# Routing of a PEER layer: the key-table multiplies move from GpSimd to VectorE

## The chip, the cores and the metric

One core of a Trainium2 chip runs the whole program. The metric is device time in microseconds (us); the figure of the kernel before is the median of three runs.

## The reference

The program is one decoder layer: a projection, RWKV-7 time mixing beside dilated window attention, an output projection, and then a feed-forward part that picks single-neuron experts by product keys. The change lies in that picking ("routing"):

```python
q = jnp.einsum('bsd,dq->bsq', x, w_q).reshape(b, s, PEER_HEADS, 2, PEER_SUBKEY_DIM)
scores = jnp.einsum('bshcq,ckq->bshck', q.astype(f32), sub_keys.astype(f32))
top_s, top_i = lax.top_k(scores, PEER_TOPK)
cand_s = (top_s[..., 0, :, None] + top_s[..., 1, None, :]).reshape(b, s, PEER_HEADS, PEER_TOPK * PEER_TOPK)
cand_i = (top_i[..., 0, :, None] * PEER_N_KEYS + top_i[..., 1, None, :]).reshape(b, s, PEER_HEADS, PEER_TOPK * PEER_TOPK)
best_s, pos = lax.top_k(cand_s, PEER_TOPK)
expert = jnp.take_along_axis(cand_i, pos, axis=-1)
gate = jax.nn.softmax(best_s, axis=-1).astype(x.dtype)
```

There are 512 tokens, 8 heads, 2 x 128 keys of 128 numbers, and the best 16 of each. `take_along_axis` is what this change is about: the row and the column of each chosen expert are looked up by the position of the candidate.

## The kernel before, in words

Five stages follow each other, with a barrier of all engines between them: projection and attention, preparation of the scan, scan, output projection (`finish`), routing (`route`), experts (`experts`). Only `route` is touched.

**TensorE** works in `route` through 45 tiles (`ROUTE_TILES`, the first one was done in `finish`), each of 24 matmuls in three passes (high part by high part, low by high, high by low): 16 query tiles ("q", 512 columns) and 29 hidden tiles that belong to the experts ("h", 384 columns). After the two query tiles of a head it multiplies them by the keys (`scores`, line 1752). Ahead of the last tile it turns the finished tables (`turn_tables`, line 1761), for which it waits on the semaphore `s_keys` that VectorE raises.

**ScalarE** makes the high part of each weight tile (line 1722), takes each finished tile out of PSUM (lines 1705, 1709) and takes the scores of a head out of PSUM (`take_scores`, line 1695). There are two buffers for scores, so `take_scores(h)` waits on `s_top` until VectorE is done with head h-2. At step 39 of 0 to 47 it waits on `s_sub` and computes the exponentials of the gates (line 1729). All this stands in one queue, in this order: high part of tile i, then tile i-1 out of PSUM, then scores.

**GpSimd** makes the low part of each weight tile (line 1675: raw minus high, 1,024 numbers a partition). TensorE can't begin a tile without it. Three weight buffers (`SPL`) lie between. Between low parts, from tiles 12, 21 and 30 on, it runs `weigh` (line 1671).

**VectorE** picks: for each head `max`, `max_index` and `match_replace` over the scores, then four additions that form 64 candidates of top scores (`cand`, line 1857), then the best 16 of these (their last instructions stand on line 1870). After each second head (pair m = 0 to 3) it runs `mark(m)`: it turns the 16 positions of 8 head-and-token groups into two tables of marks, `wide[0]` (line 1806, is_ge) and `wide[1]` (line 1828, is_equal), 2,048 numbers a partition each. The tables must then be multiplied by the steps of the row keys (`delta`) and by the column keys (`keyf`), and added up over 16 (`add_up`, line 1833), which gives the row and the column of each expert. The multiplying is done by GpSimd for pairs 0 to 2 (`weigh`, in 8 quarters of 512 numbers a pair), and the adding up for pair m-1 by VectorE ahead of `mark(m)`, after waiting on `s_mul`. For the last pair VectorE multiplies by itself (line 1887) and adds up at once. The order of every engine is written out by hand.

Of the kernel before, what the change touches and what calls it, by code (L numbers as in the profile page):

```python
# [25 lines left out]
ALU = mybir.AluOpType  # L26
# [18 lines left out]
TOPK = 16  # L45
# [136 lines left out]
def bc(ap, axis, n):  # L182

    ap = ap.unsqueeze(axis)
    shape = list(ap.shape)
    shape[axis] = n
    return ap.to_broadcast(shape)
# [1411 lines left out]
def route(nc, S, dram):  # L1599
# [4 lines left out]
    NM = PH // 2  # L1604
    TH = 2 * TT
# [8 lines left out]
    with ExitStack() as ctx:  # L1614
        def sb(name, shape, dt=F32):
            return ctx.enter_context(nc.sbuf_tensor(name, shape, dt))
# [19 lines left out]
        keyf = sb("key_table", [P, 2, TH, TOPK])  # L1636
        delta = sb("row_steps", [P, TH, TOPK])
        wide = [S.wout_raw[:, 2 * w:2 * w + 2, :].rearrange("p a (x b) -> p (a x) b", b=TOPK) for w in range(2)]
# [8 lines left out]
        s_sub, s_e, s_eq, s_mul, s_keys, s_tr, s_out = (  # L1647
            sem("q_sub"), sem("q_e"), sem("q_eq"), sem("q_mul"), sem("q_keys"), sem("q_tr"), sem("q_out"))
        block = ctx.enter_context(nc.Block())

        @block.sync
        def _(sp):
            sp.dma_start(keys[:, :, :], dram["keys_t"]).then_inc(s_k, 16)
            for i in range(RQ, NW + RQ):
                if i - RQ >= SPLIT:
                    sp.wait_ge(s_lo, i - RQ - SPLIT + 1)
                src = route_source(dram, i) if i < NW else dram["u_t"][:, NEARLY + i - NW, :]
                sp.dma_start(raw[:, i % RQ, :], src).then_inc(s_raw[i % RQ], 16)
            for r in range(3):
                sp.wait_ge(s_ahead[r], 16 * len(range(r, NEARLY, 3)))  # L1660

        @block.gpsimd
        def _(pool):
            st = Steps(pool, S.own_pool, S.counts)

            def weigh(m, w, part):

                pool.wait_ge(s_eq, 2 * m + w + 1)
                rows = slice(part * TH // 4, (part + 1) * TH // 4)
                x = wide[w][:, :, :].rearrange("p (h k) b -> p h k b", k=TOPK)[:, rows]  # L1670
                st.do(pool.tensor_tensor(x, x, bc((delta[:, rows, :], keyf[:, 1, rows, :])[w], 2, TOPK), ALU.mult), s_mul)

            for n in range(SPLIT, NW):
                pool.wait_ge(s_hi, n - SPLIT + 1)
                st.do(pool.tensor_tensor(w_lo[:, n % SPL, :], raw[:, n % RQ, :], w_hi[:, n % SPL, :].bitcast(F32),  # L1675
                                         ALU.subtract), s_lo)
                for m, after in enumerate((12, 21, 30)):
                    if after <= n < after + 4:
                        for part in range(2):
                            weigh(m, (n - after) // 2, 2 * ((n - after) % 2) + part)  # L1680
            for m in range(2):
                pool.wait_ge(s_hi, NW + m - SPLIT + 1)
                st.do(pool.tensor_tensor(S.u_lo[:, m, :], raw[:, (NW + m) % RQ, :], S.u_hi[:, m, :].bitcast(F32),
                                         ALU.subtract), s_lo)
# [101 lines left out]
        def _(dve):  # L1786
            st = Steps(dve, S.own_dve, S.counts)
            v = nc.vector
# [42 lines left out]
            def add_up(m, w):  # L1831

                st.do(v.tensor_reduce(tab[:, w, :, m * 2 * TOPK:(m + 1) * 2 * TOPK],
                                      wide[w][:, :, :].rearrange("p (t x) b -> p t x b", t=TT), AX, ALU.add),
                      s_keys)
# [3 lines left out]
            for h in range(PH):  # L1839
# [33 lines left out]
                if h % 2:  # L1873
                    m = h // 2
                    if m == NM - 1:
                        bst = best[:, :, :, :].rearrange("p t h k -> p (t h) k")
                        st.do(v.tensor_tensor(ex[:, :, :], bst, bc(bst[:, :, 0], 2, TOPK), ALU.subtract), s_sub)
                    if m:
                        for w in range(2):
                            dve.wait_ge(s_mul, 8 * (m - 1) + 4 * (w + 1))  # L1880
                            add_up(m - 1, w)
                        st.settle()
                    mark(m)
            st.settle()
            for w, table in ((1, keyf[:, 1, :, :]), (0, delta[:, :, :])):
                x = wide[w][:, :, :].rearrange("p (h k) b -> p h k b", k=TOPK)
                st.do(v.tensor_tensor(x, x, bc(table, 2, TOPK), ALU.mult))
                st.settle()
                add_up(NM - 1, w)
            dve.wait_ge(s_e, 1)  # L1890
            st.do(v.tensor_reduce(small[:, :], ex[:, :, :], AX, ALU.add))
            st.settle()
# [617 lines left out]
```

## Time and profile before

| | us |
|---|---|
| median of the runs | 1675.16 (1674.53 to 1675.22) |
| the profiled execution's own time | 1673.26 |
| its span | 1671.3 |
| TensorE busy | 1623.7 (97%) |
| VectorE busy | 1310.2 (78%) |
| ScalarE busy | 699.2 (42%) |
| GpSimd busy | 586.9 (35%) |

`route` runs from about 389 us to about 629 us of the span. A row of the timeline reads: start, duration, engine, line, operation, what is written and read, and in brackets the idle time ahead of it with what ended it. The duration of an instruction includes time in which it is held up after its start. A row of the waits reads: engine and line that waited, what it waited for, total us, times, longest.

### The profile page before, as it was taken

The page shows a single profiled execution, that of the slowest core. Times are in us where ns is not written, and L with a number is a line of the kernel's source. Part 1 is how long each engine was busy: PE and PEld are TensorE (multiplying, and loading weights), DVE is VectorE, ACT ScalarE, POOL GpSimd, SP SyncE. Part 2 cuts the span into 40 slices and gives each one's busy share as a digit, 9 for nine tenths or more (in the row PEclk, how much of TensorE's full clock was granted, in tenths as well). Part 3 has the DMA queues.
Part 4 walks back from the last instruction along what each step waited for, and adds up shares of the span by engine and source line. Part 5 has one row for each costly group of instructions (what it writes and reads, how often), then busy time and mean ns, then how long its engine had stood idle before and what let it go on. Part 6 is the DMA issues. An engine that isn't in the chain of part 4 may idle for free.

```text
span 1671.3 us, 28105 instructions
## 1 busy us (share of the span) xinstructions
PE 1623.7 (97%) x10843; PEld 1437.1 (86%) x10843; DVE 1310.2 (78%) x2704; ACT 699.2 (42%) x1065; POOL 586.9 (35%) x396
## 2 busy tenths in 40 slices
PE   9999999998999999999999999999999999999997
PEld 7876589887888899999989999999999998777886
DVE  6557686883999988898556678888888888888777
ACT  5234542343333346988733333333333333333334
POOL 3100064102567760000012246665556665442110
PEclk9999999999999999999999999999999999999999
DMA  6331010132333453655798789999999999999994
GB/s 259 101 102 50 1 53 4 59 108 84 98 120 108 138 170 117 265 216 213 267 346 284 253 320 336 364 359 345 348 364 352 349 351 339 367 401 341 325 318 166
DMA packets 129572, 382.93 MB, mean 229 GB/s; under 512 B 12576, under 2 KB 52768, under 8 KB 128416
## 3 DMA queue, kind: packets, MB, share of 16 engines
q1 hardware_dynamic: 82640, 209.39, 35.7%
q0 software_dynamic: 37728, 159.40, 25.9%
q10 hardware_dynamic: 9072, 12.35, 2.0%
q8 instruction: 86, 1.41, 0.3%
q14 instruction: 46, 0.38, 0.1%
HBM read 339.94 MB, written 39.06 MB: 227 GB/s over the span
## 4 chain that ended last, share of the span: by engine, by line
PE 56%; DMA 4%; DVE 1%; ACT 1%; SPq 0%; issue 0%; DVEq 0%; ACTq 0%
PE ps L192 17%; PE ps L193 17%; PE ps L194 17%; PE ps L2319 5%; DMA mixed<-hidden_ahead 2%; DMA wq_raw<-in_u_t 1%; SPq L2012 0%; DVE v_lo L2254 0%; DVE h L2276 0%; ACT v_hi L2162 0%; DVE h L2283 0%; DVE u_lo L2190 0%; ACT u_hi L2085 0%; ACT u_selected L2123 0%; DVE h L2221 0%
## 5 line engine op out<-in xcount | busy, mean ns | idle before, releaser
L192 PE MATMUL ps<-v_hi,a_hi 128*128 128x512 f32 x768 | 300.1, 391 | 5.0 <-DVE a_lo L2257 4.7
L193 PE MATMUL ps<-v_lo,a_hi 128*128 128x512 f32 x768 | 299.6, 390 | 0.0
L194 PE MATMUL ps<-v_hi,a_lo 128*128 128x512 f32 x768 | 299.4, 390 | 0.0
L2075 POOL DMA_INDIRECT v_selected<-in_v,expert_index x128 | 186.1, 1454 | 293.2 <-DVE h L2221 279.0
L192 PE MATMUL ps<-xn_hi,u_hi 128*128 128x384 f32 (+1 forms) x800 | 272.2, 340 | 11.9 <-DVE xn_lo L1500 3.7
L194 PE MATMUL ps<-xn_hi,u_lo 128*128 128x384 f32 (+1 forms) x800 | 269.8, 337 | 0.0
L193 PE MATMUL ps<-xn_lo,u_hi 128*128 128x384 f32 (+1 forms) x800 | 269.6, 337 | 0.0
L2066 POOL DMA_INDIRECT u_selected<-in_u_rows,expert_index x128 | 179.8, 1405 | 157.6 <-DVE hidden_selected L2208 130.1
L2254 DVE TENSOR_TENSOR v_lo<-wout_raw,v_hi 128x1024 fp32r<-128x1024 f32 x128 | 156.6, 1223 | 97.8 <-ACT v_hi L2162 96.9
L2162 ACT ACTIVATE v_hi<-wout_raw 128x1024 fp32r<-128x1024 f32 x128 | 135.1, 1055 | 138.4 <-PE ps L194 138.4
L2155 ACT ACTIVATE hidden<-ps 128x384 f32<-128x384 f32 x68 | 33.4, 491 | 352.2 <-PE ps L194 341.2
L192 PEld LDWEIGHTS ps<-v_hi,a_hi 128*128 128x128 f32 x768 | 144.5, 188 | 35.5 <-DVE v_lo L2254 6.3
L194 PEld LDWEIGHTS ps<-v_hi,a_lo 128*128 128x128 f32 x768 | 144.6, 188 | 30.1
L193 PEld LDWEIGHTS ps<-v_lo,a_hi 128*128 128x128 f32 x768 | 144.5, 188 | 27.4
L2221 DVE SCALAR_TENSOR_TENSOR h<-v_selected,act_selected,h 128x1024 f32<-128x1024 f32 x128 | 163.8, 1279 | 5.4 <-DMA v_selected<-in_v,expert_index 1.8
L1675 POOL TENSOR_TENSOR wq_lo<-wq_raw,wq_hi 128x1024 fp32r<-128x1024 f32 x44 | 113.0, 2567 | 153.8 <-ACT wq_hi L1722 153.8
L192 PEld LDWEIGHTS ps<-xn_hi,u_hi 128*128 128x128 f32 x800 | 151.1, 189 | 16.2 <-issue 7.2
L2208 DVE CUSTOM_DVE_ANT_0 dot_products<-u_selected,xn_tok 128x1024 bf16<-128x1024 f32 x128 | 153.6, 1218 | 11.7 <-DMA u_selected<-in_u_rows,expert_index 11.5
L193 PEld LDWEIGHTS ps<-xn_lo,u_hi 128*128 128x128 f32 x800 | 151.1, 189 | 2.7
L2190 DVE TENSOR_TENSOR u_lo<-wq_raw,u_hi 128x1024 fp32r<-128x1024 f32 x96 | 117.0, 1219 | 44.1 <-ACT u_hi L2085 44.0
L194 PEld LDWEIGHTS ps<-xn_hi,u_lo 128*128 128x128 f32 x800 | 151.0, 189 | 0.3
L192 PE MATMUL ps<-xn_hi,wq_hi 128*128 128x384 f32 (+1 forms) x352 | 128.0, 364 | 6.6 <-POOL wq_lo L1675 6.5
(332 smaller groups left out, 3006.3 us busy)
## 6 DMA issues: line engine op xcount, KB each, us to landing
wq_raw<-in_u_t SPq DMA_DIRECT2D x128, 512.0 KB
wout_raw<-in_v SPq DMA_DIRECT2D x128, 512.0 KB
gate_matrix<-gate_stage POOLq DMA_DIRECT2D x6, 4096.0 KB, 13.8
gates<-gate_matrix SPq DMA_DIRECT2D x32, 768.0 KB
win_raw<-in_win_t SPq DMA_DIRECT2D x25, 512.0 KB, 4.0
mixed<-hidden_ahead SPq DMA_DIRECT2D x60, 192.0 KB
wq_raw<-in_wq_t SPq DMA_DIRECT2D x16, 512.0 KB
hidden_ahead<-hidden_route ACTq DMA_DIRECT2D x30, 192.0 KB, 2.0
```

What stands on the lines that cost most here:

```text
L192: nc.tensor.matmul(out, w_hi, m_hi, start=first, stop=False)
L193: nc.tensor.matmul(out, w_hi, m_lo, start=False, stop=False)
L194: return nc.tensor.matmul(out, w_lo, m_hi, start=False, stop=last)
L1675: st.do(pool.tensor_tensor(w_lo[:, n % SPL, :], raw[:, n % RQ, :], w_hi[:, n % SPL, :].bitcast(F32), ALU.subtract), s_lo)
L2066: pool.indirect_dma_start(u_sel[:, i % GB, :], None, u_rows, bass.IndirectOffsetOnAxis(S.expert[:, i:i + 1], 0)).then_inc(s_usel[i % GB], 16)
L2075: pool.indirect_dma_start(v_sel[:, k % GB, :], None, v_rows, bass.IndirectOffsetOnAxis(S.expert[:, k:k + 1], 0)).then_inc(s_vsel[k % GB], 16)
L2162: act.activation(v_hi[:, n % 2, :], v_raw[:, n % VR, :], ACT.Copy).then_inc(s_vhi, 1)
L2190: v.tensor_tensor(u_lo[:, m % 2, :], u_raw[:, (SB + m) % UR, :], u_hi[:, m % 2, :].bitcast(F32), ALU.subtract).then_inc(s_ulo, 1)
L2208: v.tensor_tensor_reduce(products[:, i % 2, :], u_sel[:, i % GB, :], S.xn_tok[:, :], 1.0, 0.0, ALU.mult, ALU.add, h_sel[:, i:i + 1]).then_ ...
L2221: v.scalar_tensor_tensor(S.h[:, GT, :], v_sel[:, k % GB, :], a_sel[:, k:k + 1], S.h[:, GT, :], ALU.mult, ALU.add).then_inc(s_sum, 1)
L2254: v.tensor_tensor(v_lo[:, p, :], v_raw[:, n % VR, :], v_hi[:, p, :].bitcast(F32), ALU.subtract).then_inc(s_vlo, 1)
L2319: last = nc.tensor.matmul(S.ps[:, 2 + 2 * (r % R) + b, at:at + P], rows[r % R][:, q, :], cols[r % R][:, q, :], start=True, stop=True)
```

## The change

`weigh` is gone, and with it `s_mul`. GpSimd makes only low parts. VectorE multiplies and adds up for every pair right behind `mark(m)`, columns first. Nothing else is changed; the two loops over the last pair's tables become part of the loop over pairs.

```diff
-            def weigh(m, w, part):
-
-                pool.wait_ge(s_eq, 2 * m + w + 1)
-                rows = slice(part * TH // 4, (part + 1) * TH // 4)
-                x = wide[w][:, :, :].rearrange("p (h k) b -> p h k b", k=TOPK)[:, rows]
-                st.do(pool.tensor_tensor(x, x, bc((delta[:, rows, :], keyf[:, 1, rows, :])[w], 2, TOPK), ALU.mult), s_mul)
-
             for n in range(SPLIT, NW):
...
-                for m, after in enumerate((12, 21, 30)):
-                    if after <= n < after + 4:
-                        for part in range(2):
-                            weigh(m, (n - after) // 2, 2 * ((n - after) % 2) + part)
...
-                    if m:
-                        for w in range(2):
-                            dve.wait_ge(s_mul, 8 * (m - 1) + 4 * (w + 1))
-                            add_up(m - 1, w)
+                    mark(m)
+                    st.settle()
+                    for w, table in ((1, keyf[:, 1, :, :]), (0, delta[:, :, :])):
+                        x = wide[w][:, :, :].rearrange("p (h k) b -> p h k b", k=TOPK)
+                        st.do(v.tensor_tensor(x, x, bc(table, 2, TOPK), ALU.mult))
                         st.settle()
-                    mark(m)
-            st.settle()
-            for w, table in ((1, keyf[:, 1, :, :]), (0, delta[:, :, :])):
-                x = wide[w][:, :, :].rearrange("p (h k) b -> p h k b", k=TOPK)
-                st.do(v.tensor_tensor(x, x, bc(table, 2, TOPK), ALU.mult))
-                st.settle()
-                add_up(NM - 1, w)
+                        add_up(m, w)
+                    st.settle()
```

GpSimd's order in `route`, before, from the first multiply of a pair on. `wout_raw` holds the mark tables; the block of eight rows stands there three times:

```order
L1675 TENSOR_TENSOR wq_lo<-wq_raw,wq_hi 128x1024 x11
L1671 TENSOR_TENSOR wout_raw<-wout_raw,row_steps 128x512 x2
L1675 TENSOR_TENSOR wq_lo<-wq_raw,wq_hi 128x1024
L1671 TENSOR_TENSOR wout_raw<-wout_raw,row_steps 128x512 x2
L1675 TENSOR_TENSOR wq_lo<-wq_raw,wq_hi 128x1024
L1671 TENSOR_TENSOR wout_raw<-wout_raw,key_table 128x512 x2
L1675 TENSOR_TENSOR wq_lo<-wq_raw,wq_hi 128x1024
L1671 TENSOR_TENSOR wout_raw<-wout_raw,key_table 128x512 x2
L1675 TENSOR_TENSOR wq_lo<-wq_raw,wq_hi 128x1024 x6
```

Now the 44 low parts of `route` stand in one row, with nothing between them.

VectorE's order behind `mark(0)` and ahead of head 2, before:

```order
L1826 TENSOR_TENSOR pos_acc<-pos_f,pos_acc 128x128 [waits own_dve]
L1828 TENSOR_TENSOR wout_raw<-consts_late,pos_acc 128x2048 [waits own_dve]
L1842 MAX top_scores<-key_scores 128x8 [waits q_sev]
L1842 MAX top_scores<-key_scores 128x8 x7
L1845 MAX_INDEX top_index<-top_scores,key_scores 128x8 [waits own_dve]
```

and now, at the same place:

```order
L1815 TENSOR_TENSOR pos_acc<-pos_f,pos_acc 128x128 [waits own_dve]
L1817 TENSOR_TENSOR wout_raw<-consts_late,pos_acc 128x2048 [waits own_dve]
L1871 TENSOR_TENSOR wout_raw<-wout_raw,key_table 128x2048 [waits q_eq]
L1822 TENSOR_REDUCE mixed<-wout_raw 128x4x32 [waits own_dve]
L1871 TENSOR_TENSOR wout_raw<-wout_raw,row_steps 128x2048
L1822 TENSOR_REDUCE mixed<-wout_raw 128x4x32 [waits own_dve]
L1831 MAX top_scores<-key_scores 128x8 [waits q_sev,q_keys]
```

Four instructions of 2,048 numbers stand between a pair's marks and the next head, for pairs 0, 1 and 2; for pair 3 they stood there before. Where the adding up of the pair before stood ahead of `mark(m)`, here behind head 5 for m = 2:

```order
L1870 MAX_INDEX pos<-best,cand_left 128x8 x3
L1833 TENSOR_REDUCE mixed<-wout_raw 128x4x32 [waits q_mul,q_top]
L1833 TENSOR_REDUCE mixed<-wout_raw 128x4x32 [waits q_mul]
L1795 CAST pos_f<-pos 128x128 [waits q_keys]
L1798 TENSOR_SCALAR pos_bits<-pos 128x128 x2
```

nothing stands now:

```order
L1859 MAX_INDEX pos<-best,cand_left 128x8 x3
L1784 CAST pos_f<-pos 128x128 [waits q_top]
L1787 TENSOR_SCALAR pos_bits<-pos 128x128 x2
```

## Rows read from the trace of the kernel before

**Rows 1.** The page, part 1: busy time and share of the span by engine.
```profile
PE 1623.7 (97%) x10843; PEld 1437.1 (86%) x10843; DVE 1310.2 (78%) x2704; ACT 699.2 (42%) x1065; POOL 586.9 (35%) x396
```
**Rows 2.** Waits of all engines, 380 to 640 us.
```profile
PE ps L192 <- POOL wq_lo L1675: 6.5, 12, 1.0
...
DVE top_scores L1842 <- ACT key_scores L1695: 20.7, 1, 20.7
```
**Rows 3.** Busy time by stretch; columns stretch, length, engines, PEclk, DMA share, GB/s.
```profile
503.00:552.00 49.00, 47.19 (x247) 41.87 (x246) 48.10 (x221) 15.74 (x22) 33.06 (x18) 1.00 0.35 116
552.00:587.40 35.40, 32.80 (x182) 30.95 (x181) 34.88 (x201) 10.73 (x15) 29.31 (x16) 1.00 0.44 145
...
624.00:631.00 7.00, 4.21 (x25) 3.89 (x23) 0.00 (x0) 3.10 (x6) 4.73 (x2) 1.00 0.43 150
631.00:660.00 29.00, 28.83 (x191) 28.86 (x192) 28.76 (x81) 20.72 (x28) 0.00 (x0) 0.94 0.35 112
```
**Rows 4.** Groups of GpSimd by line, 380 to 650 us (key_table's row is alike).
```profile
L1675 POOL TENSOR_TENSOR wq_lo<-wq_raw,wq_hi 128x1024 fp32r<-128x1024 f32 x44 | 113.0, 2567 | 153.8 <-ACT wq_hi L1722 153.8
L1671 POOL TENSOR_TENSOR wout_raw<-wout_raw,row_steps 128x512 f32<-128x512 f32 x12 | 15.3, 1301 | 0.0
```
**Rows 5.** One line of VectorE, the adding up: durations min/median/max in ns.
```profile
L1833 DVE TENSOR_REDUCE mixed<-wout_raw x8: 2275/2282/2286, 487.1 to 616.3; 128x128 f32<-128x2048 f32 x8
```
**Rows 6.** Timeline, both engines around the last pair's multiplies and the gates.
```profile
605.11 2.29 DVE L1828 TENSOR_TENSOR wout_raw<-consts_late,pos_acc 128x2048 f32<-128x2048 f32 x1
607.43 4.35 DVE L1887 TENSOR_TENSOR wout_raw<-wout_raw,key_table 128x2048 f32<-128x2048 f32 x1
...
614.02 2.28 DVE L1887 TENSOR_TENSOR wout_raw<-wout_raw,row_steps 128x2048 f32<-128x2048 f32 x1
...
619.64 0.69 DVE L1895 TENSOR_TENSOR mixed<-best_exp,exp_sum 128x512 f32<-128x512 f32 x1
...
606.25 3.38 POOL L1675 TENSOR_TENSOR wq_lo<-wq_raw,wq_hi 128x1024 fp32r<-128x1024 f32 x1 [2.31 <-ACT wq_hi L1722]
...
610.42 3.63 POOL L1675 TENSOR_TENSOR wq_lo<-wq_raw,wq_hi 128x1024 fp32r<-128x1024 f32 x1 [0.79 <-ACT wq_hi L1722]
```
**Rows 7.** Timeline of VectorE: the candidates of six heads, and one short copy.
```profile
420.84 0.61 DVE L1857 TENSOR_TENSOR cand<-top_scores 128x64 f32<-128x64 f32 x4
...
435.14 2.08 DVE L1857 TENSOR_TENSOR cand<-top_scores 128x64 f32<-128x64 f32 x4
...
446.05 2.37 DVE L1807 COPY row_steps<-key_table 128x8 f32<-128x8 f32 x1
...
463.24 4.95 DVE L1857 TENSOR_TENSOR cand<-top_scores 128x64 f32<-128x64 f32 x4
...
481.88 1.26 DVE L1857 TENSOR_TENSOR cand<-top_scores 128x64 f32<-128x64 f32 x4
...
512.69 2.85 DVE L1857 TENSOR_TENSOR cand<-top_scores 128x64 f32<-128x64 f32 x4
...
562.07 7.19 DVE L1857 TENSOR_TENSOR cand<-top_scores 128x64 f32<-128x64 f32 x4
```
**Rows 8.** Timeline: ScalarE's steps that wait on VectorE, and VectorE's steps that release them.
```profile
471.85 0.22 DVE L1870 FIND_INDEX8 pos<-best,cand_left 128x8 uint32<-128x64 f32 x1
...
519.19 0.22 DVE L1870 FIND_INDEX8 pos<-best,cand_left 128x8 uint32<-128x64 f32 x1
...
587.48 0.69 DVE L1877 TENSOR_TENSOR best_exp<-best 128x512 f32<-128x512 f32 x1
...
478.17 1.09 ACT L1695 ACTIVATE key_scores<-ps 128x512 f32<-128x512 f32 x2 [1.29 <-PE ps L1752]
...
522.76 1.09 ACT L1695 ACTIVATE key_scores<-ps 128x512 f32<-128x512 f32 x2 [1.29 <-PE ps L1752]
...
592.85 1.28 ACT L1729 ACT_TABLE_LOAD   x1
```
**Rows 9.** Timeline of TensorE: the tables are turned, ahead of the last tile.
```profile
622.89 1.14 PE L1761 MATMUL ps<-consts_late,mixed 128*128 128x128 f32 x9
```

## The prediction

> **What bounds the kernel now.** I read the page's busy shares first: TensorE is busy for 97% of the span [rows 1], so a change moves the time only where it moves TensorE. Next the waits of the routing stage: TensorE stands still for 6.5 us there, in 12 pieces, because a low part from GpSimd is late [rows 2]. That is all that this change could take off TensorE directly. Then who else is near the path. VectorE waits once in the whole stage, for the first scores (20.7 us [rows 2]); from 411 us on it never waits for another engine: busy 48.10 of 49.00 us and 34.88 of 35.40 us [rows 3]. GpSimd in the same two stretches is busy for 33.06 and 29.31 us. So VectorE has no idle time to put new work in, and whatever is added there comes out later by its full length. Who waits for VectorE shows the slack, in three places:
>
> - TensorE turns the tables at 622.89 [rows 9]; VectorE's last table is done at 619.64 + 0.69 = 620.33 [rows 6]. Slack 2.6 us.
> - ScalarE takes the scores of head 6 at 522.76; the buffer is free at 519.19 + 0.22 = 519.41. Slack 3.35 us. For head 4 it is 478.17 less 472.07, 6.1 us [rows 8].
> - ScalarE begins the exponentials at 592.85; VectorE's subtraction ends at 587.48 + 0.69 = 588.17. Slack 4.7 us [rows 8].
>
> Queued behind each of ScalarE's waits are the next high parts, hence GpSimd's low parts, hence TensorE: a late ScalarE is a late TensorE within a tile or two.
>
> **A second thing the timeline shows: the two engines hold each other up.** A multiply of the last pair takes 2.28 us, its twin 4.35 us [rows 6]. The long one started at 607.43 while a low part of GpSimd, begun at 606.25, ended at 609.63; it was finished 2.15 us later, so it did nothing until GpSimd was through. The next low part begins at 610.42 and takes 3.63 us, having waited until 611.78 for that multiply. The adding up is never held up: eight times 2.28 us within 0.01 [rows 5]. Even a copy of 8 numbers took 2.37 us [rows 7]. The four candidate additions of a head take 0.61 us undisturbed; in the heads that run beside `weigh` (2, 4, 6) they took 4.95, 2.85 and 7.19 us, in heads 0, 1 and 3 they took 0.61, 2.08 and 1.26, and heads 5 and 7 read like head 0 [rows 7]. So what GpSimd does costs VectorE time, and the change trades one for the other.
>
> **The change, part by part.**
>
> 1. *GpSimd loses 24 multiplies* of 1.30 us each, 31 us [rows 4]. GpSimd isn't the bound; of this TensorE could get back at most its 6.5 us of waits.
>
> 2. *VectorE gains six multiplies* of 2,048 numbers (two each for pairs 0, 1, 2): 6 x 2.28 = **+13.7 us** [rows 6]. The number of additions stays at eight.
>
> 3. *Candidate additions meet fewer GpSimd instructions.* Heads 2, 4 and 6 lose (4.95 + 2.85 + 7.19) less 3 x 0.61 = 13.2 us now. Without `weigh` GpSimd still makes a low part of 2.4 us every five or six us, and the five heads without `weigh` beside them lost 0, 1.47, 0.65, 0 and 0 us, 0.42 on average. I take 3 x 0.42 = 1.3 us for the three: **-11.9 us**. Bounds: all 13.2 saved, or one whole low part met in each head (6.6 left), which saves 6.6.
>
> 4. *The new multiplies can themselves be held up.* Before, behind the second mark table (line 1828) came a MAX, under which GpSimd ran for nothing; now a multiply comes, as in the last pair, where it cost 4.35 less 2.28 = 2.07 us, while the second multiply there lost nothing [rows 6]. There are 44 low parts [rows 4] in some 230 us, one in 5.2 us; a table takes 2.29 us, so one falls into it in about 4 of 10 cases and costs 2.1: 0.9 us a pair. One that starts during the first adding up delays the second multiply by 1.3 us on average, again in 4 of 10 cases: 0.5 us. I take 1.5 us a pair: **+4.5 us**. Bounds: nothing, and 6 x 2.07 = 12.4 us. One of two held up in the last pair speaks for a value below the middle.
>
> 5. *Order.* Pair m is now added up before the next head, not after it, so the two additions of a pair (4.6 us) move forward too. That does nothing to the end of VectorE's work, but to what stands between.
>
> The waits inside `mark` (about two of 2.2 us in each of marks 0 to 2) I leave as they are: low parts come at the same pace.
>
> **What becomes of it at the three places.**
>
> - Last table: 13.7 - 11.9 + 4.5 = +6.3 us, less 2.6 of slack: TensorE 3.7 us late.
> - Scores of head 6, behind head 4: two pairs of 4 x 2.28 less one pair of additions moved out, 18.3 - 4.6 = 13.7; less 5.7 (heads 2 and 4: 4.34 + 2.24 - 0.84), plus 3.0 for held-up multiplies: +11.0 us. Less 3.35 of slack ScalarE stands for 7.6 us. Head 4's take: 9.1 - 3.9 + 1.5 = +6.7 against 6.1: about half a microsecond.
> - Exponentials: three pairs of 9.1 less two pairs of additions (9.1) = 18.3; -11.9 + 4.5 = +10.9, less 4.7 of slack: **6.2 us** late.
>
> These don't add up, since each is measured against the time before. ScalarE enters the exponentials 7.6 us late at most, less what TensorE no longer loses to `weigh` after head 6 (most of 4 us, since later low parts are no longer queued behind multiplies), so some 3 to 4 us late; the subtraction isn't there until +6.2. From there on the chain of ScalarE, GpSimd and TensorE has no slack (TensorE is at its pace of one hidden tile in some 4.2 us and already waits now and then), so the 6.2 us stay. The last table at +3.7 is then not late any more. The 6.5 us of waits vanish in the new ones. All stages behind run behind a barrier and are TensorE's, so they shift as a whole. **Sum: +6.2 us.**
>
> The Trainium skill's page "Perfetto Trace Analysis", section "Optimizing Scalar/DVE Operations", says that with VectorE saturated, moving work off it may help, GpSimd included, though between these two it may not since they share a port. Its first half speaks against this change; by it alone, with nothing given back, the exponentials would come 18.3 - 4.7 = 13.6 us late. The candidate rows above speak for the second half, and I go by them.
>
> **TensorE's clock.** It is granted 1.00 (2.4 GHz) in the routing stretches, and 0.94 in the 29 us that follow the barrier, where TensorE had been idle for some 2.8 of 7 us [rows 3]: 6% of 29 us, 1.7 us, is what a drop of that kind costs. A stall at head 6 might bring one; it would lie within the 2 to 3 us before the exponentials' wait. One at the exponentials would add up to 1.7 us. Kept for the range.
>
> **Against the runs.** The profiled execution took 1673.26 us; the median is 1.9 us above it. 1673.26 + 6.2 = 1679.5, and at the median 1675.16 + 6.2 = **1681.4 us**. A difference of 0.2% (3.35 us) is about what a measurement of this kernel can tell from no change; faster means below 1671.8, slower above 1678.5.
>
> **Rivals.**
>
> *A. Every multiply is held up* (0.16). With the bound of 12.4 us in place of 4.5 the exponentials come 18.3 - 11.9 + 12.4 - 4.7 = 14.1 us late: 1689.3. For it: a waiting low part takes its turn as soon as the table ends. Against it: one of two held up in the last pair. The Trainium skill, "SBUF — State Buffer", section "Who interferes with whom", lets a VectorE instruction with two SBUF inputs contend with GpSimd, the loser waiting for the whole instruction; it decides who, not how often.
>
> *B. The port gives back nearly all* (0.20). No candidate addition and no new multiply is held up: the subtraction at 18.3 - 13.2 = +5.1 against 4.7 of slack, 0.4 us late; head 6's scores at 13.7 - 6.6 = +7.1 against 3.35, a stall of 3.7 us which the vanished waits behind it cover. Time 1675.6, no change that can be told.
>
> *C. Faster: the waits on low parts go and nothing comes in their place* (0.10). It decides at head 6's scores: VectorE must be less than 3.35 us late there. Even B leaves +7.1, so at least two of the six or so waits inside the marks (2.2 us each) would have to fall away as well. Then TensorE gets back its 6.5 us, less what GpSimd loses behind six new multiplies (0.4 x 1.1 x 6 = 2.7 us): 1675.16 - 3.8 = 1671.4. For it: low parts that are no longer queued behind `weigh` may fall more evenly. Against it: VectorE has no idle time.
>
> **How the numbers follow.** Forecast 0.54; A 0.16; B 0.20; C 0.10. Slower 0.70, same 0.20, faster 0.10. The range runs from B's lower side, 1674.5, to just past A, 1690.
>
> **What would show it.** In the profile after: six more multiplies on VectorE of 2.3 or some 4.4 us; the candidates of heads 2, 4 and 6 near 0.6 to 2 us; ScalarE's scores of head 6 ahead of which it idles for VectorE by some 7 us, and the exponentials' table load or activation likewise by 2 to 3 us; TensorE waiting for low parts in one piece of several us near 525 us and one near 600; VectorE still without idle time. I am wrong if TensorE's idle time in the stage doesn't grow beyond 10 us, or if the candidate additions stay as long as they are.

## The result, and the profile after

The changed kernel takes 1682.72 us in the median (1679.88 to 1686.15, six runs) beside 1675.19 us for the kernel before (six runs too): ratio 1.0055 with a 95% interval of 1.0044 to 1.0066, so 7.5 us slower. The span of its profiled execution is 1679.5 us, 8.2 us more.

The page of the changed kernel, part 1, answers to [rows 1]: GpSimd has lost 27 us, VectorE has gained 5.5 us, less than the 13.7 us of its six new multiplies, and TensorE is busy for 2.1 us more.

```profile
PE 1625.8 (97%) x10843; PEld 1438.6 (86%) x10843; DVE 1315.7 (78%) x2710; ACT 699.4 (42%) x1065; POOL 559.9 (33%) x372
```

The waits of the changed kernel, all engines, 380 to 650 us, in the same columns as [rows 2]:

```profile
PE ps L192 <- POOL wq_lo L1668: 13.7, 6, 6.2
...
ACT key_scores L1684 <- DVE pos L1859: 11.0, 2, 7.2
```

Twelve small waits of TensorE (6.5 us) have become six of 13.7 us. The second row is the new one: ScalarE waits for VectorE to give a score buffer back. In the timeline of ScalarE in the changed kernel these are heads 4 and 6, and the third row is where the exponentials begin:

```profile
481.09 1.09 ACT L1684 ACTIVATE key_scores<-ps 128x512 f32<-128x512 f32 x2 [3.83 <-DVE pos L1859]
...
533.07 0.60 ACT L1684 ACTIVATE key_scores<-ps 128x512 f32<-128x512 f32 x1 [7.15 <-DVE pos L1859]
...
601.94 1.28 ACT L1718 ACT_TABLE_LOAD   x1
```

Of each idle time in brackets some 1.3 us would have been there anyway, for TensorE's scores, as in [rows 8]. At the exponentials there is no idle time, since VectorE's subtraction had ended at 600.29 + 0.69 = 600.98:

```profile
600.29 0.69 DVE L1866 TENSOR_TENSOR best_exp<-best 128x512 f32<-128x512 f32 x1
```

TensorE's timeline in the changed kernel, behind the first wait and behind the second:

```profile
485.61 0.54 PE L192 MATMUL ps<-xn_hi,wq_hi 128*128 128x512 f32 x1 [2.92 <-POOL wq_lo L1668]
485.95 0.63 PE L193 MATMUL ps<-xn_lo,wq_hi 128*128 128x512 f32 x1
486.38 0.63 PE L194 MATMUL ps<-xn_hi,wq_lo 128*128 128x512 f32 x1
...
537.58 0.79 PE L192 MATMUL ps<-xn_hi,wq_hi 128*128 128x512 f32 x1 [6.23 <-POOL wq_lo L1668]
538.17 0.63 PE L193 MATMUL ps<-xn_lo,wq_hi 128*128 128x512 f32 x1
538.60 0.63 PE L194 MATMUL ps<-xn_hi,wq_lo 128*128 128x512 f32 x1
...
540.65 0.40 PE L193 MATMUL ps<-xn_lo,wq_hi 128*128 128x512 f32 x1
540.89 0.39 PE L194 MATMUL ps<-xn_hi,wq_lo 128*128 128x512 f32 x1
```

The low part is late by 2.92 and by 6.23 us, and then the first matmuls stand 0.43 us apart, later ones 0.23. These are matmuls at the low level of the clock: eight behind the first wait, about six behind the second. They lose 1.5 and 1.3 us on top of the idle time, 2.8 us together. The row of the stretch with the second one (columns as in [rows 3]) has a granted clock of 0.93 where it had been 1.00:

```profile
503.00:552.00 49.00, 41.78 (x210) 36.48 (x209) 48.04 (x221) 13.88 (x20) 18.58 (x7) 0.93 0.32 102
```

VectorE's part. One line of the changed kernel, its multiplies (durations min/median/max in ns), and the row of its candidate additions in the groups by line, 392 to 640 us (busy us, mean ns):

```profile
L1871 DVE TENSOR_TENSOR wout_raw<-wout_raw,key_table x4: 4333/4346/4350, 454.3 to 613.6; 128x2048 f32<-128x2048 f32 x4
L1871 DVE TENSOR_TENSOR wout_raw<-wout_raw,row_steps x4: 2279/2281/2336, 460.9 to 620.1; 128x2048 f32<-128x2048 f32 x4
```

```profile
L1846 DVE TENSOR_TENSOR cand<-top_scores 128x64 f32<-128x64 f32 (+2 forms) x32 | 8.8, 335 | 0.0
```

The first multiply behind the marks is held up for all four pairs, the second for none. The candidate additions take 8.8 us in all (four a head, so 32), where the same group took 21.7 us in the kernel before.

For the experiments I use one table. "From the first low part" means: from the start of GpSimd's first low part of the stage, so that what happens in other stages doesn't count. "Last table" is the end of VectorE's last product of the gates; "turned" the start of TensorE's last transpose of the tables; "port waits" the sum over VectorE's marks, candidate additions and multiplies of what a row of the timeline shows above the shortest row of the same instruction in any of the kernels. "Port" stands for what VectorE and GpSimd share and pass from one to the other. The three stage columns come from one profiled execution of each kernel.

| kernel | last table | turned | port waits | median | ratio, 95% |
|---|---|---|---|---|---|
| before | 228.5 | 232.0 | 36.9 | 1675.19 | |
| changed | 234.0 | 241.5 | 28.0 | 1682.72 | 1.0055 (1.0044 to 1.0066) |
| three_buffers | 235.8 | 243.3 | 29.6 | 1683.87 | 1.0056 (1.0039 to 1.0074) |
| three_buffers_late_exp | 242.4 | 243.0 | 36.3 | 1684.52 | 1.0073 (1.0049 to 1.0098) |
| late_pair | 237.5 | 238.1 | 31.0 | 1682.27 | 1.0061 (1.0040 to 1.0082) |
| no_weigh | 217.0 | 229.0 | 25.6 | 1671.94 | 0.9984 (0.9966 to 1.0002) |
| no_multiply | 218.9 | 230.7 | 25.7 | 1671.34 | 0.9990 (0.9974 to 1.0006) |
| half | 228.8 | 236.4 | 30.2 | 1679.45 | 1.0029 (1.0015 to 1.0042) |
| spread_last | 226.5 | 229.9 | 34.8 | 1672.28 | 0.9995 (0.9977 to 1.0012) |
| warm | 236.5 | 244.0 | 30.8 | 1686.59 | 1.0085 (1.0057 to 1.0113) |
| warm_fit | 234.4 | 237.7 | 28.5 | 1679.28 | 1.0035 (1.0022 to 1.0048) |
| half_low | 218.4 | 221.1 | 12.4 | 1662.46 | 0.9927 (0.9906 to 0.9948) |
| halves_before | 223.5 | 227.7 | 31.7 | 1669.71 | 0.9979 (0.9960 to 0.9998) |
| halves_after | 228.7 | 237.1 | 22.9 | 1679.01 | 1.0023 (1.0009 to 1.0036) |

The kernel before that stands beside each ratio ran in the same session (medians 1672.8 to 1675.2), so medians of different rows compare less well than ratios. One row needs care: in no_multiply VectorE's first MAX of the stage comes 20.6 us after the first low part, in all others 19.0 to 19.4 us, so that its figures are some 1.4 us too long beside theirs.

### The profile page after: what moved, and what is told of

The parts are those of the page before. It is cut to its first block, busy times and chain, and to the rows that moved or that the text cites. A ratio compares the mean times of both kernels' runs of the same rounds, so it can differ in the third digit from the quotient of the medians.

```text
span 1679.5 us, 28089 instructions
## 1 busy us (share of the span) xinstructions
PE 1625.8 (97%) x10843; PEld 1438.6 (86%) x10843; DVE 1315.7 (78%) x2710; ACT 699.4 (42%) x1065; POOL 559.9 (33%) x372
## 4 chain that ended last, share of the span: by engine, by line
PE 56%; DMA 3%; DVE 2%; ACT 0%; issue 0%; SPq 0%; DVEq 0%; ACTq 0%
PE ps L192 17%; PE ps L193 17%; PE ps L194 17%; PE ps L2304 5%; DMA mixed<-hidden_ahead 2%; DMA hidden_ahead<-mixed 1%; DVE v_lo L2239 0%; DVE h L2206 0%; DVE h L2261 0%; ACT v_hi L2147 0%; DVE h L2268 0%; DVE u_lo L2175 0%; DVE dot_products L2193 0%; ACT u_selected L2108 0%; DVE hidden L2235 0%
## 5 line engine op out<-in xcount | busy, mean ns | idle before, releaser
L192 PE MATMUL ps<-xn_hi,u_hi 128*128 128x384 f32 (+1 forms) x800 | 272.7, 341 | 11.8 <-DVE xn_lo L1500 3.7
L1668 POOL TENSOR_TENSOR wq_lo<-wq_raw,wq_hi 128x1024 fp32r<-128x1024 f32 x44 | 116.8, 2656 | 190.3 <-ACT wq_hi L1711 190.3
L192 PEld LDWEIGHTS ps<-v_hi,a_hi 128*128 128x128 f32 x768 | 144.1, 188 | 34.8 <-DVE v_lo L2239 5.8
L194 PEld LDWEIGHTS ps<-v_hi,a_lo 128*128 128x128 f32 x768 | 144.2, 188 | 30.2
L2193 DVE CUSTOM_DVE_ANT_0 dot_products<-u_selected,xn_tok 128x1024 bf16<-128x1024 f32 x128 | 153.6, 1218 | 12.5 <-DMA u_selected<-in_u_rows,expert_index 12.4
L192 PE MATMUL ps<-xn_hi,wq_hi 128*128 128x384 f32 (+1 forms) x352 | 129.1, 367 | 14.0 <-POOL wq_lo L1668 13.7
```

The source lines that it names most:

```text
L192: nc.tensor.matmul(out, w_hi, m_hi, start=first, stop=False)
L194: return nc.tensor.matmul(out, w_lo, m_hi, start=False, stop=last)
L2193: v.tensor_tensor_reduce(products[:, i % 2, :], u_sel[:, i % GB, :], S.xn_tok[:, :], 1.0, 0.0, ALU.mult, ALU.add, h_sel[:, i:i + 1]).then_ ...
```

## The experiments

**three_buffers: take ScalarE's waits for a score buffer away.**

```diff
-        sc = sb("key_scores", [P, 2, TT, 2, NKEY])
+        sc = sb("key_scores", [P, 3, TT, 2, NKEY])
...
-                if h >= 2:
-                    act.wait_ge(s_top, h - 1)
+                if h >= 3:
+                    act.wait_ge(s_top, h - 2)
```

(and `h % 3` for `h % 2` where the buffer is chosen)

> The changed kernel with three score buffers instead of two, so that ScalarE waits for VectorE's head h-3 and not h-2. Theory (ScalarE's two waits for a free score buffer, 3.8 and 7.2 us, hold TensorE up): both waits go, TensorE's two long pieces of idle time (2.9 and 6.2 us) go with them; the next wait in line is the exponentials, since VectorE's subtraction still ends near 601 us and ScalarE would now be there near 592: TensorE idles there for 5 to 8 us, and the time is only 1 to 4 us below the changed kernel, 1679 to 1682. Rival 1 (TensorE is late because low parts queue behind VectorE's multiplies): no change at all, and no wait at the exponentials. Rival 2 (only VectorE's total length counts, by the last table): also no change, with the idle time moved to the turning of the tables.

Its waits, 392 to 640 us:

```profile
PE ps L192 <- POOL wq_lo L1668: 15.7, 7, 11.8
ACT best_exp L1718 <- DVE best_exp L1866: 11.6, 1, 11.6
```

Both waits for a buffer are gone, and nothing is won: ScalarE now stands for 11.6 us ahead of the exponentials, and TensorE for 11.8 us in one piece. The theory named the place and undersized it (5 to 8 us expected). In total the kernel is as slow as the changed one (expected was a gain of 1 to 4 us), as both rivals had it. Rival 1 is out, since the wait at the exponentials is there; of rival 2 the core fits, that VectorE's length counts and not which wait shows it, although the place that it named, the turning of the tables, doesn't show it yet.

**three_buffers_late_exp: take the next wait away too.**

```diff
-                if i == NW - 7:
+                if i == NW - 4:
                     act.wait_ge(s_sub, 1)
```

> As three_buffers, and the exponentials three steps later on ScalarE (step 42, not 39). Theory: with both waits of ScalarE gone, only the last table is left, VectorE being 6 us later than before with 2.6 us of slack: 3 to 4 us above the kernel before, about 1678 to 1679, and TensorE idle ahead of the turning of the tables by 2 to 6 us. Rival 1: as the changed kernel, 1682 to 1683.

Its waits, 380 to 650 us:

```profile
PE ps L1750 <- DVE mixed L1822: 11.2, 2, 5.8
...
PE ps L192 <- POOL wq_lo L1668: 4.3, 7, 1.2
```

The idle time moved on to the turning of the tables (line 1822 there is the adding up): 11.2 us. I had expected 2 to 6 us and a time of 1678 to 1679; it is no faster than the changed kernel. The reason is in the table: the last table is ready after 242.4 us, not 234.0, since VectorE's port waits rose from 28.0 to 36.3 us. Its multiplies:

```profile
L1871 DVE TENSOR_TENSOR wout_raw<-wout_raw,key_table x4: 2291/4339/4354, 453.9 to 619.3; 128x2048 f32<-128x2048 f32 x4
L1871 DVE TENSOR_TENSOR wout_raw<-wout_raw,row_steps x4: 2280/2308/4417, 460.4 to 625.8; 128x2048 f32<-128x2048 f32 x4
```

One of the second multiplies is held up here too, and three instructions of the last marks beside. While TensorE stands still, no low part is asked for, and VectorE has the port for itself. Without the stall the low parts come on and VectorE pays 8.3 us for them. So a stall that is removed comes back as port waits, and then as a wait for the last table: my theory (remove the waits one by one, and 3 to 4 us stay) falls, and the one that the further runs test is that VectorE's whole length, its work plus what GpSimd takes from it, is the bound.

**late_pair: the same work on VectorE, but ahead of the next pair's marks.**

```diff
+                    if m:
+                        weigh_and_add(m - 1)
                     mark(m)
...
+            weigh_and_add(NM - 1)
```

(`weigh_and_add` holds the multiplies and additions that stand behind `mark(m)` in the changed kernel)

> The multiplies stay on VectorE, but a pair is multiplied and added up where the kernel before added it up: ahead of the marks of the next pair, not behind its own. Theory: at head 4 and head 6 VectorE is then some 4.6 to 9 us less late, ScalarE's waits for a score buffer fall from 11 us to under 1 us, the subtraction comes 0 to 2 us late against 4.7 us of slack, and only the last table is late, by 3 to 4 us: about 1678 to 1679. Rival 1 (collisions at the port): as many multiplies, as many collisions, no change from the changed kernel.

As expected ScalarE doesn't wait for VectorE, neither at the scores nor at the exponentials, and TensorE's waits on low parts are 5.7 us. What is left is the last table, 237.5 us after the first low part, 9.0 us later than before; TensorE waits 4.0 and 1.8 us for tables. Turned at 238.1, the stage is 3.4 us shorter than in the changed kernel. The whole time missed what was expected, though: 1682.27 us, not 1678 to 1679, with a ratio of 1.0061 that can't be told from the changed kernel's 1.0055, as the rival had it. So in its one profiled execution the order costs 3.4 us of the 9.5 us in the stage and the work the rest, and the medians of whole runs don't bear the 3.4 us out.

**no_weigh and no_multiply: the multiplies left out, on either side.** no_weigh is the kernel before with

```diff
-                for m, after in enumerate((12, 21, 30)):
-                    if after <= n < after + 4:
-                        for part in range(2):
-                            weigh(m, (n - after) // 2, 2 * ((n - after) % 2) + part)
...
-                            dve.wait_ge(s_mul, 8 * (m - 1) + 4 * (w + 1))
```

> The kernel before without GpSimd's 24 multiplies: the marks of pairs 0 to 2 are added up unmultiplied, so this work is left out of the output. It shows what GpSimd's multiplies cost by themselves. Theory: TensorE's 6.5 us of waits on low parts shrink to about 2 us, VectorE's candidate additions in heads 2, 4 and 6 lose 10 to 13 us of waits, and the time is 4 to 5 us below the kernel before, 1670 to 1671. Rival: the waits on low parts have their cause elsewhere (the ScalarE, GpSimd and TensorE loop has no slack), and the time stays at 1674 to 1675.

and no_multiply is the changed kernel with

```diff
-                        st.do(v.tensor_tensor(x, x, bc(table, 2, TOPK), ALU.mult))
+                        if m == NM - 1:
+                            st.do(v.tensor_tensor(x, x, bc(table, 2, TOPK), ALU.mult))
```

> The changed kernel without VectorE's multiplies of pairs 0 to 2 (they are left out of the output; pair 3 is as it was), the adding up where the change puts it. The three runs on ScalarE's waits showed the idle time of TensorE going from one wait on VectorE to the next. Theory (VectorE's own time is the bound of the stage): without 13.7 us of multiplies and what they lose at the port, the last table is ready 8 us or more before TensorE asks, all of TensorE's waits but those on low parts (about 4 us) are gone, tables turned at 619 to 621 us as in the kernel before without weigh, 1670 to 1673 us. Rival (what counts is that the adding up stands behind its own pair, ahead of the next head): ScalarE still waits for a score buffer of head 6 by some us, since the additions are still there, and the time stays above 1677.

Both leave the multiplying of pairs 0 to 2 out, so their output isn't the program's. GpSimd's multiplies cost TensorE 3.0 us in the stage (232.0 against 229.0) and VectorE 11.5 us of its slack. VectorE's multiplies cost the stage 10.8 us by the table (241.5 against 230.7), and 12.2 us counted from VectorE's first MAX, by which no_multiply isn't 1.4 us too long; VectorE itself ends 16.5 us later by that count. From the first MAX on, no_multiply turns its tables after 210.1 us and no_weigh after 209.9 us, so that moving only the additions costs next to nothing. The three parts add up: 12.2 for VectorE's multiplies, less 2.9 for GpSimd's, plus 0.2 for the additions, is the 9.5 us by which the changed kernel's stage is longer. So the theory holds, and its rival is out: with the additions behind each pair's marks but without the multiplies, no wait for VectorE is left in the stage. In the whole time no_weigh gains less than was expected: 1671.94 us with a ratio whose interval includes one, not 1670 to 1671. TensorE's waits on low parts don't go away with `weigh` either: 4.2 us in no_weigh, where about 2 had been expected, and 4.6 us in no_multiply, where about 4 had been.

**half: columns on VectorE, rows on GpSimd.**

```diff
-                        for part in range(2):
-                            weigh(m, (n - after) // 2, 2 * ((n - after) % 2) + part)
+                        weigh(m, 0, n - after)
...
                     mark(m)
+                    if m < NM - 1:
+                        st.settle()
+                        x = wide[1][:, :, :].rearrange("p (h k) b -> p h k b", k=TOPK)
+                        st.do(v.tensor_tensor(x, x, bc(keyf[:, 1, :, :], 2, TOPK), ALU.mult))
+                        st.settle()
+                        add_up(m, 1)
```

> Halfway: for pairs 0 to 2 VectorE multiplies and adds up the column table right behind the marks, GpSimd multiplies the row table, one quarter a tile, and VectorE adds that up ahead of the next marks as before. Theory (VectorE's own time bounds the stage): 3 x 2.28 = 6.8 us more multiplying, each held up by 2.1 us, less about half of what the candidate additions get back: VectorE's last table 5 to 8 us later, less 2.6 us of slack, so 2 to 5 us over the kernel before, 1676 to 1679. Rival (the two engines' shares of the port are what counts, and fewer GpSimd multiplies give back more than VectorE's cost): at or below the kernel before, 1670 to 1674.

The ratio of 1.0029 (4.9 us) lies at the upper end of the theory's 2 to 5 us, the median of 1679.45 just above its 1679: about half of the way. But the last table is only 0.3 us late, not 5 to 8; what holds the stage up is again ScalarE at one score buffer (4.9 us), as half of the work moved forward, and TensorE's matmuls are slow behind the stall of 4.0 us that follows. The size was nearly right, the place not.

**spread_last: GpSimd's last eight multiplies one a tile.**

```diff
-                    if after <= n < after + 4:
+                    if m < 2 and after <= n < after + 4:
...
+                    if m == 2 and after <= n < after + 8:
+                        weigh(m, (n - after) // 4, (n - after) % 4)
```

> The kernel before with the last pair's eight GpSimd multiplies spread over eight tiles, one each, in place of four tiles with two each (a low part of 2.4 and one multiply of 1.3 us fit into a hidden tile of 4.2 us, two don't). Theory: the 2.6 us that TensorE waits for low parts between 552 and 575 us shrink to about 1 us, nothing else moves unless VectorE waits for the last multiplies: 1 to 2 us less, the tables turned at 621 to 622, in the median not to be told from the kernel before. Rival: VectorE must wait for the last multiply ahead of its last marks and gives it back: tables turned at 623 or later.

The stage is 2.1 us shorter (229.9 against 232.0) and TensorE's waits on low parts are 5.2 us, not 6.5. The whole time can't be told from the kernel before.

**warm and warm_fit: what of the loss is the clock.** Ahead of the tile that is late behind heads 4 and 6 of the changed kernel:

```diff
+                if n in (after_head(4) + 2, after_head(6) + 2):
+                    stay_warm(nc, S, 7, (12, 26)[n > after_head(4) + 2])
```

The first of the two runs had 24 and 52 in place of 12 and 26.

> The changed kernel with 24 and 52 small dummy matmuls on TensorE (constants, into a PSUM bank that nothing else uses then) ahead of the tile that is late behind head 4 and behind head 6. They fill the two idle pieces of 2.9 and 6.2 us. Theory (part of the loss is TensorE's clock: granted 0.93 in the stretch with the long stall): the granted clock is 1.00 there, the tables are turned 2 to 4 us earlier than at 633.2, limited then by the last table at about 627. Rival (the clock's loss lies in time in which TensorE would have waited anyway, for ScalarE and GpSimd): tables turned at 633 as in the changed kernel, and about 1682 to 1684.

In warm the dummies took 5.5 and 11.8 us and themselves held the tiles up, so the run says little: 8.2 us more than fits into the idle time, and the stage only 2.5 us longer (expected was 2 to 4 us shorter).

> The warm run again with 12 and 26 dummy matmuls. The first one's took 5.5 and 11.8 us, about twice the idle pieces of 2.9 and 6.2 us, and so pushed the tile behind them by themselves. With these they take some 2.8 and 5.9 us and fill the idle time without passing it. Theory (each long stall costs TensorE some 1.2 us at half clock behind it, 2.4 us in all, on top of the idle time): from the first low part to the turning of the tables 238 us against 240.6 in the changed kernel and 231.1 in the kernel before; so 2 to 3 us less time, 1680 to 1681. Rival (ScalarE and GpSimd would have held TensorE up in that time anyway): 240 to 241 us there, and 1682 to 1684.

The row of the same stretch in warm_fit has the full clock, with ScalarE's waits for VectorE unchanged (11.0 us):

```profile
503.00:552.00 49.00, 47.55 (x270) 42.68 (x268) 48.00 (x223) 14.06 (x20) 19.68 (x9) 1.00 0.31 103
```

The tables are turned 3.8 us earlier than in the changed kernel (237.7 against 241.5) with VectorE's last table at nearly the same place (234.4 against 234.0). Some 2.8 us of it are the two slow starts, and 1.0 us is the wait for a low part behind the exponentials, 0.6 us long in place of 1.6. The ratio is 1.0035 against 1.0055; the intervals overlap.

**half_low: GpSimd holds the port for half as long.** three_buffers_late_exp with

```diff
+                some = D if n < SPLIT + SPL else D // 2
-                st.do(pool.tensor_tensor(w_lo[:, n % SPL, :], raw[:, n % RQ, :], w_hi[:, n % SPL, :].bitcast(F32),
-                                         ALU.subtract), s_lo)
+                st.do(pool.tensor_tensor(w_lo[:, n % SPL, 0:some], raw[:, n % RQ, 0:some],
+                                         w_hi[:, n % SPL, 0:some].bitcast(F32), ALU.subtract), s_lo)
```

> three_buffers_late_exp with GpSimd's low parts cut to half their width from the sixth tile on (the other half of each low part is left as an old tile had it, so that part of the computation is changed). VectorE does what it did; GpSimd holds the port for 1.2 us at a time, not 2.4. Theory (VectorE's length is its own work plus one GpSimd instruction's time for each low part that falls among its port instructions; the sum of those waits was 37 us there): the waits of VectorE fall to about half, 15 to 20 us, the last table comes 15 us or more earlier (from 242 us after the first low part to 225 or so), TensorE no longer waits at the turning nor for low parts: 1667 to 1671. Rival (VectorE's long instructions are slow by themselves or through something else than GpSimd): the multiplies and marks stay at 4.3 and 2.4 us where they were, and the time stays at 1684.

```profile
L1872 DVE TENSOR_TENSOR wout_raw<-wout_raw,key_table x4: 2293/2778/3269, 453.0 to 600.9; 128x2048 f32<-128x2048 f32 x4
L1872 DVE TENSOR_TENSOR wout_raw<-wout_raw,row_steps x4: 2280/2282/2284, 457.6 to 606.4; 128x2048 f32<-128x2048 f32 x4
```

Half of each low part isn't made here, so this kernel too leaves work out. A held-up multiply loses 1.0 us, not 2.1, and two of eight are held up, not four. VectorE does the same work as in three_buffers_late_exp, and its last table is ready 24.0 us earlier (218.4 against 242.4): port waits 12.4 us, not 36.3. TensorE never waits for a low part. The time is 22 us below three_buffers_late_exp and 0.7% below the kernel before, more than was expected (1662.46 us, not 1667 to 1671). So VectorE's long rows are GpSimd's doing. The run halves GpSimd's work and the length of its instructions at once; which of the two counts it can't say, and the next two runs, with all of the work in shorter pieces, bear on that.

**halves_before and halves_after: the low part in two halves, with the output whole.**

```diff
+                for x in (slice(0, D // 2), slice(D // 2, D)):
+                    st.do(pool.tensor_tensor(w_lo[:, n % SPL, x], raw[:, n % RQ, x],
+                                             w_hi[:, n % SPL, x].bitcast(F32), ALU.subtract), s_lo)
...
-                    pe.wait_ge(s_lo, n - SPLIT + 1)
+                    pe.wait_ge(s_lo, 2 * (n - SPLIT) + 1)
...
+                    if k == KT // 2 and n >= SPLIT:
+                        pe.wait_ge(s_lo, 2 * (n - SPLIT) + 2)
```

(and twice the count in SyncE's wait)

> The kernel before with each low part of the routing stage made in two halves of 512 numbers and TensorE waiting for the first half ahead of the tile and for the second one in its middle. The output is whole. Theory (half_low showed that the time of one GpSimd low part costs twice: TensorE waits for it, and VectorE loses one GpSimd instruction for each that falls among its port instructions): two halves cost 0.17 us more than a whole (1.285 x 2 against 2.40), but TensorE can begin 1.1 us earlier, so most of its 6.5 us of waits go, unless the last table, which has 2.6 us of slack, takes their place; VectorE's port waits fall from 37 us to 25 to 35, since a candidate addition slips in after 1.2 us. Turning of the tables 3 to 6 us earlier than in the kernel before, ratio 0.997 to 0.999. Rival (the wait only moves to the second half, or GpSimd's longer work delays everything): the same or up to 3 us slower.

> The same two halves in the changed kernel. Theory: VectorE is the bound there, so TensorE's earlier start does nothing by itself; what counts is VectorE's waits at the port, 28 us in the changed kernel. If a held-up multiply loses 1.1 us in place of 2.1, VectorE is 3 to 8 us shorter and ScalarE's waits for a score buffer shrink from 11 us to 5 or less: 1675 to 1680. Rival: each low part is met twice, once per half, and VectorE loses as much as before: 1682 to 1684.

TensorE's waits in halves_before, 380 to 640 us:

```profile
PE ps L192 <- POOL wq_lo L1676: 4.2, 6, 1.4
```

The tables are turned 4.3 us earlier than in the kernel before, and the ratio is 0.9979 with the interval just below one: a version with its whole output that beats the kernel before by 0.2%. TensorE's waits on low parts went only from 6.5 to 4.2 us, where most of them had been expected to go. In the changed kernel the halves bring VectorE's port waits from 28.0 to 22.9 us and its last table 5.3 us forward, and the ratio from 1.0055 to 1.0023; ScalarE's waits for VectorE stay at 10.5 us, though, where 5 or less had been expected, since ScalarE and TensorE come earlier as well.

## Why the prediction was right, and where a step of it missed

The direction, the range and nearly the size were right: +6.2 us forecast, +7.5 us measured in the medians. The place from which the size was taken was wrong, though, so its closeness is in part luck. The steps one by one:

- *Six multiplies of 2.28 us for +13.7 us on an engine without idle time.* Right: VectorE has one wait in the stage as before (20.7 us for the first scores).
- *Candidate additions: -11.9 us.* Right: heads 2, 4 and 6 gave back 12.0 us, and with the other heads it is 21.7 - 8.8 = 12.9 us. The reading behind it had a slip: head 5 doesn't read like head 0, it lost 1.6 us in the kernel before.
- *New multiplies held up: +4.5 us.* Measured 2.05 + 2.07 + 2.06 = 6.2 us and nearly nothing for the second ones: the first multiply is held up every time, not in 4 of 10 cases, half of rival A. That isn't a rule either: in three_buffers two of four first multiplies took 2.29 us. The marks, left as they were, lost 2.2 us less. Together the last table came 5.5 us later, forecast +6.3.
- *Head 6's scores, ScalarE standing for 7.6 us.* The place was right. Of the 7.15 us of idle time 1.3 would have been there anyway, so VectorE caused 5.9 us; TensorE stood for 6.2 us. Against the first low part the buffer came free 12.8 us later (forecast 11.0), and ScalarE took the scores 9.5 us later (forecast 7.6), some of it lost at head 4 already.
- *Head 4's scores, half a microsecond.* Missed: ScalarE took them 2.1 us later, and TensorE stood for 2.9 us. Head 2 was 8.1 us late against the first low part, not 6.7: its candidates lost 1.19 us where I had 0.42, and the first multiply 2.05 where I had 1.5. ScalarE was also there 0.4 us earlier.
- *The exponentials as the place that decides, 6.2 us.* This step failed: nobody waited there. ScalarE came to them at 601.94, after the subtraction (600.98). Against the first low part the subtraction was 12.0 us later than before (forecast 10.9), which with 4.7 us of slack is 7.3 us late; but ScalarE came 8.3 us later, and I had it only 3 to 4 us late. It started from 9.5 us at head 6, not 7.6. And the short waits of TensorE between head 6 and the exponentials gave back 2.4 us (3.4 before, 1.0 now), not most of 4, of which the slow start behind the stall took 1.3 again.
- *The clock, kept for the range.* It belongs into the sum: two slow starts of 1.5 and 1.3 us.

With these the stage adds up: 2.9 + 6.2 (TensorE's two stalls, from ScalarE's two waits) - 1.9 (13.7 less 9.1 is 4.6 us of short waits, 6.5 before) + 2.8 (clock) - 0.6 (six waits fewer; the second matmul behind each starts 0.1 us late) = 9.4 us, measured 9.5 at the turning. *All stages behind shift as a whole* held up to the last stage's second half: TensorE's first matmul with an expert's output weights comes 10.2 us later (865.5 against 855.3), the last one 8.2 us later (1669.9 against 1661.7). Where the 2 us went there wasn't looked into. They are a second piece of luck: the forecast of 6.2 us is nearer to the 7.5 us of the whole than to the 9.5 us of the stage that it was worked out for.

The three runs on waits show why the number came out near for a partly wrong reason. Heads 4 and 6, the exponentials and the last table are all one thing, VectorE's lateness; which of them shows it depends on the order and the buffers, and taking one away gives little or nothing.

The Trainium skill's page "Perfetto Trace Analysis", section "Optimizing Scalar/DVE Operations", says that with VectorE saturated moving work to GpSimd may make sense, and that between these two it might not help because they share a port. Here the multiplies pay on GpSimd (the kernel before is faster by 0.55%), but by far less than their 13.7 us on VectorE, since beside them the candidate additions lose 12.9 us at the port. The trace agrees with both halves, and what decides between them are the 6.2 us of port waits that the multiplies meet on VectorE: 13.7 + 6.2 less 12.9 and the marks' 2.2 leaves 4.8 us of the 5.5 by which the last table comes later.

## What to carry to other kernels

When an engine has no idle time, find everyone who waits for it and the slack of each, but expect to see one bound through all of them: removing the wait that the profile names moves the idle time to the next one. Where VectorE and GpSimd both work, count a GpSimd instruction twice, once as its own time and once as a wait for each that falls among VectorE's two-input, copy and cast instructions; shorter GpSimd instructions help both sides, and a consumer that can start on the first half gains again. Compare inside the stage, from one fixed event to another, where the rest of the program varies by as much as the effect (the first low part stands between 390.8 and 394.6 us in these profiles, behind the same code), and try a second event, as no_multiply shows.

## What the runs showed of the hardware that had not been expected

- A stall of TensorE shortens VectorE: between three_buffers and three_buffers_late_exp VectorE's instructions differ in nothing, and its last table is 6.6 us later where TensorE isn't stalled ahead of the exponentials.
- A multiply directly behind another long port instruction was held up in 4 of 4 cases in the changed kernel, by 2.05 to 2.07 us each, and in 2 of 4 in three_buffers; an adding up (one input, reduced) in none of eight.
- After 2.9 us of idle time eight 512-column matmuls ran at the low level of the clock (0.43 us apart, not 0.23), and after 6.2 us about six, although the granted clock had been 1.00 up to then; small dummy matmuls in the idle time kept it at 1.00.
- Halving GpSimd's low parts, their work and their length, in a stage in which they keep it busy for about half of the time, took 22 us off the whole beside three_buffers_late_exp.
